# Mask products of pairs in row tiles behind the value products, directly ahead of the turning

## What was changed

In rounds whose scores contract over 64 rows or fewer, the masks are issued behind values(p-4) and ahead of turning(p-3). In rounds of the latent attention (96 rows) the order stays. The same instructions run in both kernels.

```diff
@@ -703,7 +703,12 @@
                 for j in pair:
                     lhs, rhs = jobs[j].scores[i]
                     pe.matmul(psum[:, j % SB, 0:jobs[j].width], lhs, rhs, start=(i == 0), stop=False)
-            for j in pair:
+
+        def whole_rows(p):
+            return jobs[2 * p].scores[0][0].shape[0] > P // 2
+
+        def masks(p):
+            for j in (2 * p, 2 * p + 1):
                 first = jobs[j].width - jobs[j].mask.shape[1]
                 pe.matmul(psum[:, j % SB, first:jobs[j].width], ident_half[:], jobs[j].mask, start=False,
                           stop=True).then_inc(scored, 1)
@@ -748,6 +753,8 @@
                 pe.wait_ge(sem, count_needed)
             if p < pairs:
                 scores(p)
+                if whole_rows(p):
+                    masks(p)
             if p == HOLD and held is not None:
                 finish_woven(held["pe"])
             if p == VALUES:
@@ -755,6 +762,8 @@
                     pe.wait_ge(sem, count_needed)
             if 0 <= p - VALUES < pairs:
                 values(p - VALUES)
+            if p < pairs and not whole_rows(p):
+                masks(p)
             if p == TURN:
                 for sem, count_needed in turns_ready:
                     pe.wait_ge(sem, count_needed)
```

## What the kernel has to compute

```python
s = jnp.einsum('bqhd,bkhd->bhqk', q_blk, k) * scale      # scores
s = jnp.where(causal, s, -jnp.inf)                       # mask
p = jax.nn.softmax(s, axis=-1)
o = jnp.einsum('bhqk,bkhd->bqhd', p, v)                  # values
```

## The kernel as it stood

| | us |
|---|---|
| median of three runs | 2068.6 (2067.43 to 2068.76) |
| the profiled execution's own time | 2065.72 |
| its span in the profile | 2064.0 |
| PE busy | 1996.0 (97%) |
| DVE busy | 1118.0 (54%) |
| ACT busy | 834.6 (40%) |
| POOL busy | 361.2 (17%) |

### One profiled run, no edit

The page is one execution under the profiler, slowest core; times in us unless marked ns, Lnnn a source line. Parts: engine busy times, 40 slices in busy tenths (PEclk is TensorE's granted clock), DMA queues, the critical chain, the costliest instruction groups (busy, mean ns, idle before and its releaser), DMA issues. The chain is left out here.

```text
span 2064.0 us, 27440 instructions
## 1 busy us (share of the span) xinstructions
PE 1996.0 (97%) x10484; PEld 1606.1 (78%) x10488; DVE 1118.0 (54%) x2037; ACT 834.6 (40%) x1736; POOL 361.2 (17%) x345
## 2 busy tenths in 40 slices
PE   8999999999999999999999999799999999999997
PEld 7777588888887877568888888688787987886686
DVE  5789644423434499835643643579775331525555
ACT  4445633312333244744322332453443334534632
POOL 1336700000000153840000000003031330004300
PEclk9999999999999999999999999999999999999999
DMA  6321023322323332013543433223224322341232
GB/s 192 97 78 52 1 82 102 102 96 89 102 102 88 109 105 75 12 52 103 203 135 112 162 118 108 92 74 90 83 75 142 80 73 92 94 141 42 82 123 82
DMA packets 177524, 198.27 MB, mean 96 GB/s; under 512 B 38756, under 2 KB 140787, under 8 KB 176883
## 3 DMA queue, kind: packets, MB, share of 16 engines
q1 hardware_dynamic: 177394, 196.53, 31.0%
HBM read 180.74 MB, written 11.55 MB: 93 GB/s over the span
## 5 line engine op out<-in xcount | busy, mean ns | idle before, releaser
L161 DVE TENSOR_TENSOR weight_pairs<-weight_ring,weight_pairs 128x1024 fp32r<-128x1024 f32 (+4 forms) x293 | 355.7, 1216 | 397.0 <-ACT weight_pairs L152 395.9
L182 PE MATMUL psum<-operand,weight_pairs 128*128 128x512 f32 x1320 | 526.6, 399 | 11.4 <-PEq L230 8.6
L183 PE MATMUL psum<-operand,weight_pairs 128*128 128x512 f32 x1320 | 516.9, 392 | 0.0
L184 PE MATMUL psum<-operand,weight_pairs 128*128 128x512 f32 x1320 | 516.4, 391 | 0.0
L152 ACT ACTIVATE weight_pairs<-weight_ring 128x1024 fp32r<-128x1024 f32 (+4 forms) x293 | 303.5, 1038 | 525.2 <-PE psum L184 510.6
L182 PEld LDWEIGHTS psum<-operand,weight_pairs 128*128 128x128 f32 x1320 | 248.8, 189 | 71.2 <-issue 19.3
L184 PEld LDWEIGHTS psum<-operand,weight_pairs 128*128 128x128 f32 x1320 | 248.6, 188 | 53.7
L183 PEld LDWEIGHTS psum<-operand,weight_pairs 128*128 128x128 f32 x1320 | 249.0, 189 | 50.5 <-issue 1.0
L903 POOL TENSOR_SCALAR probs<-probs,stats 128x128 f32<-128x128 f32 (+3 forms) x176 | 162.9, 942 | 228.8 <-DVE stats L805 228.6
L182 PE MATMUL psum<-weight_pairs,hidden 128*128 128x512 f32 x512 | 200.6, 392 | 0.0
L184 PE MATMUL psum<-weight_pairs,hidden 128*128 128x512 f32 x512 | 200.0, 391 | 0.0
(11 more groups left out here) (433 smaller groups left out, 2762.9 us busy)
## 6 DMA issues: line engine op xcount, KB each, us to landing
weight_ring<-in_w_in_dram SPq DMA_DIRECT2D x100, 512.0 KB, 3.7
weight_ring<-in_w_up_dram SPq DMA_DIRECT2D x64, 512.0 KB, 3.7
weight_ring<-in_w_down_dram SPq DMA_DIRECT2D x64, 512.0 KB, 3.6
weight_ring<-in_w_out_dram SPq DMA_DIRECT2D x24, 512.0 KB, 3.6
ada_rows<-in_ada_w_dram SPq DMA_DIRECT2D x24, 512.0 KB, 4.7
spilled<-v_t SPq DMA_DIRECT2D x22, 256.0 KB, 4.3
weight_ring<-in_w_in_dram SPq DMA_DIRECT2D x20, 256.0 KB, 2.9
weight_ring<-in_w_proj_a_dram SPq DMA_DIRECT2D x8, 512.0 KB, 3.4
```

Source lines behind the costliest of these rows:

```text
L161: dve.tensor_tensor(self.pairs[:, i % SPLIT_RING, 1, 0:n], self.buf[:, i % RING, 0:n], self.pairs[:, i % SPLIT_RING, 0, 0:n].bitcast(F32), ...
L182: pe.matmul(out, lhs[0], rhs[0], start=start, stop=False)
L183: pe.matmul(out, lhs[0], rhs[1], start=False, stop=False)
L184: return pe.matmul(out, lhs[1], rhs[0], start=False, stop=stop)
```

## Expected

TensorE's order of products was taken to bound the kernel. Saved passages, 8.6 us at most, less 2 us for late row maxima and full VectorE, left 6.6 us gain: 2062 us, 8 times in 10 between 2056 and 2069.

## On the chip

The kernel now needs 0.61% more time.

The changed kernel is slower: 2085.16 us (2082.95 to 2088.31, four runs) against 2068.01 us (2066.46 to 2068.76, four runs) for the kernel before on the same chip; the ratio of the two is 1.0061, interval 1.0036 to 1.0086. The profiled execution took 2082.95 us, with a span of 2081.2 us against 2064.0 us.

A forecast was written before the change was run, and what follows sets the result against it.

The forecast's parts named there:

- The gain: Both layers and dilated attention: one 0.12 us passage between array shapes saved in each of 72 rounds, 8.6 us at most.
- The loss: Row maxima start later by the value products' length, with two rounds' slack; 2 us off for this and nearly full VectorE.
- A part of the gain was to be lost where VectorE is nearly full: Where VectorE is busy 17.30 of 19 us, part of the gain fails; included in the 2 us taken off.
- The strongest way to the other side: Values wait for copies the masks no longer cover: 0.2 us in each of 72 rounds, 2074 us; slower given 0.13.

## Afterwards

### Why the prediction was wrong

It forecast 2062 us, 6.6 us faster, with a range of 2056 to 2069 us; the kernel took 2085.16 us, slower by a ratio of 1.0061 (1.0036 to 1.0086).

**The main cause of the outcome** is a loop between TensorE and VectorE in the dilated attention. VectorE issues its copy of an earlier pair's turned probabilities behind the row maxima of the pair at hand. Once the masks stand behind the value products, the circle closes: masks release the row maxima, behind them comes the copy, the copy releases the next value products, and only behind those come the next masks. One turn of it is 1.72 us where TensorE alone needed 1.37, TensorE waited 9.9 us for these copies against 1.9, and the stage took 52.98 us against 45.74 (about 1.3 us of it because the clock fell to half near its end). With nothing changed but the values one round later and a buffer more for each copy, which cuts the circle, the same late masks took 43.28 us (43.97 us with the masks ahead), and the whole kernel was at a ratio of 1.0013 (0.9997 to 1.0028) to the kernel before.

**The gain: a passage between two shapes of the array costs 0.12 us, and one is saved in each of 72 rounds. The size was about right, the count was wrong.** Where TensorE still set the pace, rounds fell by 0.13 to 0.16 us, and masks to turning took 0.12 us from start to start instead of 0.22. The Trainium skill, TensorEngine Tiling (Array Packing), Key Properties, says that changing the tiling mode drains TensorE; the traces agree, with 0.10 us less between these two starts. But only eleven rounds of a layer's 24 gained clearly, 1.6 us in layer 0, and in the dilated attention the saving went into a longer wait.

**The loss: row maxima start later, but have two rounds until the score bank is needed again, so 2 us were taken off for this and for a full VectorE. This is the step that failed.** In place of the 2 us the runs showed a net loss of 7.2 us in the dilated attention and of 2.2 us in each layer. The step counted rounds and not their lengths, and looked at the score banks alone. Two things were missed. First, behind a pair of 512 columns the next round is the shortest one (128 columns), and right behind that the wide pair's bank is wanted again: late masks there turned a wait of 0.26 us into 1.11 us, and four rounds of a layer lost 2.9 us together. Putting the masks of only these pairs back, besides those of the dilated attention, gave 2071.55 us against 2075.32 with the dilated ones alone, a ratio of 0.9991 (0.9977 to 1.0004) to the kernel before. Second, row maxima hold up what VectorE issues behind them, and the values needed just that; this is the main cause above.

**A part of the gain was to be lost where VectorE is nearly full: this was not where the main loss arose.** In the dilated attention VectorE was busy 6.98 of 13 us and made the loss all the same. How full it was did not show the circle; its order of issue did. Where it was nearly full, 17.30 of 19 us in the sliding-window group of layer 0, the rounds gained nothing and lost 0.9 us, most of it in one round in which the turning waited for GpSimd's normalisation; whether the full VectorE is behind that was not tested. The Trainium skill, Perfetto Trace Analysis, Tensor Engine Instruction (MATMUL, LD_WEIGHTS), calls VectorE's queue strictly first in, first out; the trace agrees: in a round of the changed kernel the copy started 0.81 us after the turning began, behind row maxima on which it does not depend.

**The strongest way to the other side named the right wait without its reason.** It saw value products waiting for copies that the masks no longer cover, at 0.2 us in each of the 72 rounds, 2074 us, and gave slower only a chance of 0.13. They do wait, 0.42 us in a round of 128 columns, but in the dilated attention alone. The copy's place in time was taken as given there, ending 0.11 us before the values would start; a late VectorE stood as a mere condition, and that the late masks themselves push its copy back was not seen.

**Not foreseen at all** were 5.5 of the 17.2 us of span that were lost, outside of the two layers' attentions and the dilated one, nearly all in stretches at half clock. 2.5 us of them stand right behind the dilated attention. As far as one trace of each kernel shows, they follow from its slow rounds; the rest was not tied to the change.

### What to carry to other kernels

Before an instruction is moved later on a full engine, follow what it releases through the other engines' order of issue, back to the engine itself: if anything issued behind the released work feeds what now stands ahead of the moved instruction, a circle has been closed, and its length, not the busy shares, is the new round. Slack counted in rounds has to be taken at the shortest round that follows the longest one. Cutting such a circle with one more buffer for each copy and one round more of lag cost no time here (the kernel before with this edit alone was at a ratio of 0.9990, 0.9968 to 1.0012), and it shows at once what the move itself is worth.

### What the runs showed of the hardware that was not expected

Slow rounds were followed by a fall of TensorE's clock. In the changed kernel TensorE was busy 9.37 of 13 us late in the dilated attention, and from 1932.76 us on, over the last 4.7 us of that stage and 5.5 us behind it, the granted clock was 0.50 of 2.4 GHz, the lower of its two levels:

```profile
1933.00:1943.00 10.00, 8.78 (x29) 5.93 (x30) 1.38 (x6) 6.83 (x10) 1.87 (x3) 0.50 0.55 203
```

Behind the dilated attention of the kernel before the clock stayed at 1.00:

```profile
1923.00:1930.00 7.00, 7.00 (x32) 5.76 (x32) 0.68 (x3) 6.94 (x11) 2.44 (x2) 1.00 0.33 117
```

The trace's record of the granted clock has, 48 to 49 us after the stage's start, this half-clock stretch of 10.2 us in the changed kernel, and one of 3.4 and one of 6.8 us in the two kernels with VectorE's copy ahead, whose rounds were long too. It has none there in the kernel before, in the two with late values or in the two with the dilated attention put back. Other half-clock stretches moved between kernels without such a pattern: 38.1 us in all in the trace before, 61.8 us after, 41.6 to 72.2 us in the experiments. That is why rounds and stages at full clock, and not whole spans of single traces, carry the reading here.
